# Encoder block on eight cores: other items for the next head's key pieces in attention

### What is the reference?

```python
q, k = rms_norm(q, g_qn), rms_norm(k, g_kn)      # 64 + 32 rotary dims
s = jnp.einsum('bhqd,bhkd->bhqk', q_blk, k) * scale
p = jax.nn.softmax(s, axis=-1)
o = jnp.einsum('bhqk,bhkv->bhqv', p, v)
```

### Which lines change?

Before, the eight key pieces of the next head stand at items 28, 38, 48, 58, 68, 78, 88 and 98 of each of the heads 0 to 6. Now they stand at 27, 41, 47, 53, 59, 73, 80 and 87 in head 0, and at 9, 20, 27, 41, 52, 59, 73 and 84 in the heads 1 to 6.

```diff
+    KEYS_AT = ((27, 41, 47, 53, 59, 73, 80, 87), (9, 20, 27, 41, 52, 59, 73, 84))
     for n_ in range(1024):
         h_, i_ = n_ // 128, n_ % 128
...
-        if h_ < 7 and i_ >= 28 and i_ < 108 and i_ % 10 == 8:
-            order3.append(("k", h_ + 1, (i_ - 28) // 10))
+        if h_ < 7 and i_ in KEYS_AT[h_ > 0]:
+            order3.append(("k", h_ + 1, KEYS_AT[h_ > 0].index(i_)))
```

### What did one profiled run look like?

How to read it: one execution, slowest core, us unless ns; L and a number is a source line. 1 busy time by engine, 2 the same in 40 slices (tenths; PEclk the granted TensorE clock), 3 DMA queues, 4 the chain that set the end, 5 groups by cost and what they waited for, 6 DMA issues and landing times.

```text
span 2575.0 us, 36708 instructions; the slowest of 8 cores (2564.1 to 2575.0 us)
## 1 busy us (share of the span) xinstructions
PE 2338.5 (91%) x11834; PEld 1048.6 (41%) x11834; DVE 1124.9 (44%) x1655; ACT 1500.1 (58%) x2191; POOL 358.9 (14%) x428
## 2 busy tenths in 40 slices
PE   1687888969999999999999999888799999999998
PEld 0343444424334334443343334444444444444443
DVE  2677776765233424342433214566433361322313
ACT  1665665649999999999999993455311241011010
POOL 0031221300000000000000004477400001011110
PEclk8798998979999999999999999999899999999999
DMA  8344435212110101010101201000321335243536
GB/s 194 131 139 157 151 130 165 71 52 66 31 46 25 50 17 64 10 57 17 63 9 51 50 1 33 17 1 16 70 43 29 46 103 50 21 46 30 48 36 149
DMA packets 126328, 160.11 MB, mean 62 GB/s; under 512 B 76592, under 2 KB 79168, under 8 KB 125248
## 3 DMA queue, kind: packets, MB, share of 16 engines
q1 hardware_dynamic: 52864, 120.74, 14.6%
q0 software_dynamic: 73280, 37.03, 11.5%
HBM read 185.58 MB, written 8.66 MB: 75 GB/s over the span
## 4 chain that ended last, share of the span: by engine, by line
PE 67%; DVE 11%; ACT 7%; issue 6%; POOL 5%; DMA 4%; SPq 0%; DVEq 0%; ACTq 0%; POOLq 0%
PE psum L82 35%; PE psum L1018 14%; PE psum L1006 14%; ACT pt L1029 4%; DMA xs<-xT 3%; DVE rec L1069 2%; POOL gS L1174 1%; PE psum L990 1%; POOL rr L1220 1%; POOL OBt L1225 1%; POOL Qr L1181 1%; DMA xr<-xR 1%; DVE y L1480 1%; DVE rr L1483 1%; DVE Kh L1043 1%
## 5 line engine op out<-in xcount | busy, mean ns | idle before, releaser
L1029 ACT ACTIVATE pt<-psum 128x1024 bf16<-128x1024 f32 x1024 | 952.1, 1138 | 59.0 <-PE psum L1006 49.3
L1018 PE MATMUL psum<-pt,Vp 128*128 128x512 bf16 x2048 | 614.9, 381 | 0.6 <-ACT pt L1029 0.6
L1006 PE MATMUL psum<-OA,Kh 96*128 96x512 bf16 x1024 | 309.6, 383 | 14.2 <-DVE Kh L1043 10.8
L1006 PE MATMUL psum<-QTodd,Kh 96*128 96x512 bf16 x1024 | 307.0, 380 | 5.8 <-DVE Kh L1043 5.4
L1018 PEld LDWEIGHTS psum<-pt,Vp 128*128 128x128 bf16 x2048 | 165.9, 97 | 299.0 <-issue 204.6
L1741 ACT ACTIVATE f<-psum 128x512 f32<-128x512 f32 x88 | 52.5, 597 | 350.9 <-PE psum L82 350.9
L1069 DVE RECIPROCAL rec<-psum 64x512 f32<-64x512 f32 x32 | 107.4, 3355 | 271.8 <-PE psum L1018 271.5
L1043 DVE SCALAR_TENSOR_TENSOR Kh<-psum,gg,rkb 64x1024 bf16<-64x1024 f32 x64 | 81.6, 1276 | 310.9 <-PE psum L990 310.4
L82 PE MATMUL psum<-x1n,wgu 128*128 128x512 bf16 x960 | 208.5, 379 | 0.0
L82 PE MATMUL psum<-wvall,xgb 128*128 128x512 bf16 x768 | 178.9, 382 | 0.5 <-DVE qr L848 0.2
L1754 DVE TENSOR_TENSOR actT<-psum,f 128x512 bf16<-128x512 f32 x88 | 60.8, 692 | 237.1 <-PE psum L82 237.1
(11 more groups left out here) (242 smaller groups left out, 2993.1 us busy)
## 6 DMA issues: line engine op xcount, KB each, us to landing
xs<-xT SPq DMA_DIRECT2D x192, 256.0 KB, 3.9
xr<-xR SPq DMA_DIRECT2D x64, 512.0 KB, 4.1
rkb<-rkd SPq DMA_DIRECT2D x64, 384.0 KB, 3.2
yT<-f SPq DMA_DIRECT2D x32, 256.0 KB, 3.7
wgu<-wgu POOLq DMA_DIRECT2D x30, 256.0 KB, 5.8
w<-w POOLq DMA_DIRECT2D x8, 512.0 KB, 7.4
wgu_c<-wgu POOLq DMA_DIRECT2D x14, 256.0 KB, 5.7
wdn<-wdown POOLq DMA_DIRECT2D x16, 224.0 KB, 6.2
```

Source lines behind the costliest of these rows:

```text
L1006: m = pe.e.matmul(pair3(e)[:, i * 512:(i + 1) * 512], lhsT=Kh2[h % 2][:, kt * 128:(kt + 1) * 128], rhs=QT(h)[0:96, qb * TB:(qb + 1) * TB], ...
L1018: m = pe.e.matmul(po3(u), lhsT=Vp[:, kt, (h % 2) * 64:(h % 2) * 64 + 128], rhs=pt3[n % 3][:, i * 512:(i + 1) * 512], start=(kt == 0), stop ...
L1029: a.activation(out=pt3[n % 3][:], in_=pair3(("s", n))[:], func=AF.Exp).then_inc(*C.inc("exp", n))
```

### What were the times without the change?

| | before |
|---|---|
| median of three runs | 2580.84 us |
| the profiled execution, its own time | 2576.77 us |
| span of its slowest core | 2575.0 us |
| TensorE matmuls busy | 2338.5 us, 91% of the span |
| ScalarE busy | 1500.1 us, 58% |
| VectorE busy | 1124.9 us, 44% |
| attention's exponentials (L1029) busy, idle before them | 952.1 us, 59.0 us |
| reciprocals of the block ends (L1069), mean of one | 3355 ns |
| key evictions (L1043), mean of one | 1276 ns |

### Did it help?

Faster: a run takes 0.85% less time than it did.

The changed kernel takes 2559.26 us (median of five runs) against 2580.84 us; the ratio is 0.9915, 95% interval 0.9902 to 0.9927, so 0.85% faster. All ratios here, and the times of the experiments, are over executions in which both dies of the chip ran at the same clock (four of the five runs here, 2558.49 us in the median); the others are left out. The experiments are compared with runs of the kernel before beside them, 2577.86 us in the median. The profiled execution of the changed kernel took 2556.31 us.

What follows compares the result with a forecast made beforehand. ScalarE's exponentials were taken to set attention's pace. Removing seven stalls (four at 3.15 us, three at 3.70 us) was to save 23.7 us, less some 2 us given back, for 2559 us, range 2552 to 2568 us.

Steps and rivals of the forecast that it cites:

- The cause: In attention, item 98's key piece, evicted late behind the block's reciprocal, holds back the third slot and ScalarE runs dry.
- The rival: From the item-92 experiment: wide spacing from all block ends earns it together; half the gain or less, 2570 us or more.
- The size of one stall: In seven attention heads, one stall each goes: four heads at 3.15 us, three at 3.70 us, 23.7 us in all.
- What is given back: In attention, some 2 us lost: pieces seven items apart and one following the value piece at item 2.
- The other side: Early attention blocks: closer pieces bring two new 3.15 us stalls per head, ending at about 2603 us; slower given 0.02.
- The stages around attention: After attention, TensorE and ScalarE run in series into the later stages, so the end moves with them.

### Why was the prediction right?

**The cause.** The prediction held that one key piece per head, the one at item 98, queued on VectorE behind the block's 3.36 us reciprocal, that the third score behind it in the rotation of PSUM tiles had to wait, and that ScalarE, which sets the pace, ran dry. That is the main cause of the measured 0.85%, and three runs show it. With this piece alone moved to item 92 the kernel before took 0.9916 of its time, as much as the whole change gives (0.9915). With this piece alone put back to 98 the changed kernel was at 0.9992 of the kernel before. With the piece left at 98 and the reciprocal replaced by a 0.69 us product, the last blocks fell to 29.53 us, against 29.33 in a head that makes no keys. The rival, that the wide spacing of all eight pieces earns it together, falls: with the one piece moved alone attention is only 2.0 us longer than with the whole change (933.0 against 931.0 us), and with the other seven pieces moved and this one at 98 it is 945.1 us on the two cores where the clock never fell, against 945.8 us in the kernel before with its clock held up by unread matmuls. So the other seven places alone bring 0.7 us.

**The size of one stall.** The prediction read 3.15 us (even heads) and 3.70 us (odd heads) off one core's stretches and took them for all seven heads, 23.7 us. The wait and the clock behind it are two prices, and only the first is paid each time. The wait costs a block 2.2 to 2.3 us: 31.51 against 29.33 us in even heads, 33.57 against 31.30 in odd ones. Where the clock then falls, it costs another 1.5 us (33.04) or 1.7 us (35.24). The timeline of the kernel before shows both cases, the first head without a fall and the fifth with one; matmuls come in pairs (x2), the number in brackets is the wait:

```profile
664.87 0.59 PE L1006 MATMUL psum<-OA,Kh 96*128 96x512 bf16 x2 [1.92 <-DVE Kh L1043]
...
665.61 8.36 ACT L1029 ACTIVATE pt<-psum 128x1024 bf16<-128x1024 f32 x9 [1.88 <-PE psum L1006]
...
1161.47 0.59 PE L1006 MATMUL psum<-OA,Kh 96*128 96x512 bf16 x2 [1.92 <-DVE Kh L1043]
...
1162.22 1.02 ACT L1029 ACTIVATE pt<-psum 128x1024 bf16<-128x1024 f32 x1 [1.87 <-PE psum L1006]
1162.62 1.06 PE L1006 MATMUL psum<-OA,Kh 96*128 96x512 bf16 x2
...
1163.83 1.02 ACT L1029 ACTIVATE pt<-psum 128x1024 bf16<-128x1024 f32 x1 [0.59 <-PE psum L1006]
...
1165.54 2.89 ACT L1029 ACTIVATE pt<-psum 128x1024 bf16<-128x1024 f32 x3 [0.68 <-PE psum L1006]
```

After the same wait of 1.92 us the first pair of matmuls takes 0.59 us in both heads. In the fifth head the next pair takes 1.06 us, and ScalarE waits twice more, 0.59 and 0.68 us; in the first head ScalarE goes on without a wait. Behind the fifth head's wait the granted clock was 0.50 between 1162.14 and 1164.64 us, which is 1.2 of 2.4 GHz. The Trainium skill, page "TensorE: Matmul & The Clock Gate", section "Part 1: The HAM clock gate (the "warmup" mystery)", gives 1.2 and 2.4 GHz as the two states of TensorE's clock gate; the granted 0.50 and 1.00 agree. With seven matmuls that nobody reads put into this wait of the kernel before, so that TensorE stood still for 0.41 us of it in the heads 0, 2, 4 and 6 and the granted clock stayed at 1.00 where it was read, no last block on any core had the length of a fall, and the time was 0.9974 of the kernel before.

Over the eight cores of the profiled execution 32 of the 56 last blocks had a fall: six on the core that the prediction read (the slowest), two on another, four on each of the other six. So the attention's length, from the first to the last reciprocal, gained 24.4 us on that core (955.4 to 931.0) but 21.0 us on a median one (952.0 to 931.0). For four falls the sum is 4 x 2.18 + 3 x 2.27 + 4 x 1.6 = 21.9 us, less 0.8 us for what the other blocks lose. With the wait left in place but no fall, in the kernel with the unread matmuls, attention took 945.8 us; so of the 21.0 us on a median core the falls are 6.2 us, and the waits, less what is given back, 14.7 us. The two blocks that the prediction read, both with a fall, were longer by 3.71 and 3.94 us, measured by the period. Its stretches showed less than that, and most cores had fewer falls; that its sum came within 2 us of a median core's is partly luck.

**What is given back.** The prediction allowed 2 us for pieces that stand closer together and for the piece that follows the value piece at item 2. On the core that it read this was 0.8 us: first blocks of the odd heads 0.46 us longer, of heads 2, 4 and 6 0.65 us, second blocks 0.2 us longer (0.8 us in head 0), third blocks 0.5 to 1.3 us shorter in the heads 1 to 6. So the first and second blocks lost 5.4 us and the third ones, which the prediction did not name, gained 4.5 us. Both terms were too large, the stalls by about 2 us for a typical core and this one by about 1 us, and their errors mostly cancelled: that 2559.26 us stands so close to 2559 is luck.

**The other side.** The prediction's strongest case against itself was that closer pieces bring two new stalls in the early blocks of each head. They did not appear: no block of any head grew by more than 0.8 us, and of TensorE's eleven waits for the next heads' keys none is left; the 1.5 us wait at the start of attention stands in both kernels.

**The stages around attention.** The prediction let the end move by what attention gains. The median over the runs did (21.6 us against 21.0 us on a median core). On the core that the prediction read the span fell by only 20.4 us of its 24.4, since attention began 2.0 us later there (first exponential at 559.2 against 557.2 us), ahead of the change, and the part behind the last reciprocal was 1.8 us longer. Why it was, no run here tested.

### What carries over to other kernels?

Where several kinds of work share a rotation of buffers and one engine takes them in list order, put short work with a near deadline ahead of a long operation, or far enough behind it: here an eviction that ends 6.7 us behind the block's end stalled a loop with 0.92 us per item, and the same eviction six items earlier took 2.4 to 2.5 us less per block, or about 4 us where the clock had fallen, and gave back 0.65 us in the block that it moved to. Look at the period of the loop, block by block, against a block that has none of the suspected work; that gives a price that busy shares and waits don't. And count a stall of TensorE twice, once as the wait and once as the clock that may follow, and look at more than one core before multiplying.

### What did the runs show of the hardware?

A wait of TensorE of 1.8 to 1.9 us in an otherwise full stream was followed by a fall of the granted clock (to 0.50 where the stretch was read) in some heads and not in others, with the same program: by the lengths of the blocks 32 of 56 waits in one execution of the kernel before, and other heads on other cores. With the same piece at the same item in the changed kernel it was 12 of 56; why fewer, no run here tested. With unread matmuls that left 0.41 us of the wait at the core and place looked at, no block of 56 had the length of a fall. Apart from it the loop repeats very closely: in the changed kernel attention took 931.0 or 931.1 us on all eight cores, in the kernel with the unread matmuls 945.8 us, and in the kernel before 949.0 us with two falls, 952.0 to 952.2 us with four and 955.4 us with six. So what looked like differences between cores in attention was this.
